# Last mixer: two output chunks rounded and split in earlier steps of the heads, the third behind them

**Trace summary.** How to read it: one execution, slowest core, us unless ns; L and a number is a source line. 1 busy time by engine, 2 the same in 40 slices (tenths; PEclk the granted TensorE clock), 3 DMA queues, 4 the chain that set the end, 5 groups by cost and what they waited for, 6 DMA issues and landing times.

```text
span 1825.9 us, 30773 instructions
## 1 busy us (share of the span) xinstructions
PE 1683.9 (92%) x12733; PEld 1348.3 (74%) x12733; DVE 936.8 (51%) x1542; ACT 691.7 (38%) x1029; POOL 49.3 (3%) x53
## 2 busy tenths in 40 slices
PE   6998999887888878899999999999999999899998
PEld 6987866555555545788888778887888888568887
DVE  4786451111111111766668666666666666446665
ACT  5444451011110101544463264445444444444443
POOL 2000000000000000200001300000000000000000
PEclk9999999899999998999999999999999999699999
DMA  9634369999999999555643036544565542125560
GB/s 305 202 140 152 116 231 422 429 428 429 428 429 428 428 428 402 189 178 188 207 153 124 1 116 206 172 173 161 184 206 172 173 159 96 46 71 179 187 207 23
DMA packets 167980, 409.51 MB, mean 224 GB/s; under 512 B 5351, under 2 KB 137598, under 8 KB 155628
## 3 DMA queue, kind: packets, MB, share of 16 engines
q1 hardware_dynamic: 166048, 404.54, 59.0%
q0 software_dynamic: 1632, 4.01, 0.8%
q10 hardware_dynamic: 236, 0.06, 0.0%
HBM read 407.54 MB, written 1.05 MB: 224 GB/s over the span
## 4 chain that ended last, share of the span: by engine, by line
PE 71%; DMA 19%; DVE 5%; ACT 3%; issue 1%; SPq 0%; ACTq 0%; DVEq 0%
PE bank L1077 18%; DMA odd_expert<-in_w_up_dram 15%; PE bank L558 10%; PE bank L560 9%; PE bank L559 9%; PE bank L1079 9%; DMA odd_expert<-in_w_gate_dram 4%; PE bank L888 3%; PE bank L1058 2%; PE bank L676 2%; PE bank L702 2%; DVE wlo L1712 1%; PE bank L913 1%; ACT whi L1267 1%; DVE x L1744 1%
## 5 line engine op out<-in xcount | busy, mean ns | idle before, releaser
L1077 PE MATMUL bank<-x,whi 128*128 128x512 f32 x1408 | 501.2, 400 | 6.5 <-DVE wlo L1712 5.2
L1079 PE MATMUL bank<-x,wlo 128*128 128x256 f32 x1408 | 395.7, 281 | 0.0
L1077 PEld LDWEIGHTS bank<-x,whi 128*128 128x128 f32 x1408 | 265.2, 188 | 74.8 <-DVE wlo L1712 5.9
L2212 DVE TENSOR_TENSOR wlo<-raw,whi 128x2048 fp32r<-128x2048 f32 x120 | 273.9, 2310 | 34.8 <-ACT whi L1571 29.2
L1079 PEld LDWEIGHTS bank<-x,wlo 128*128 128x128 f32 x1408 | 266.6, 189 | 1.5
L1571 ACT ACTIVATE whi<-raw 128x2048 fp32r<-128x2048 f32 x120 | 225.3, 1912 | 60.8 <-PE bank L560 60.8
L1712 DVE TENSOR_TENSOR wlo<-raw,whi 128x2048 fp32r<-128x2048 f32 x67 | 152.8, 2288 | 68.4 <-ACT whi L1267 67.4
L1267 ACT ACTIVATE whi<-raw 128x2048 fp32r<-128x2048 f32 x67 | 127.1, 1910 | 46.2 <-PE bank L560 40.5
L558 PE MATMUL bank<-whi,hh_hi 128*128 128x512 f32 x352 | 138.5, 394 | 0.0
L560 PE MATMUL bank<-wlo,hh_hi 128*128 128x512 f32 x352 | 137.7, 391 | 0.0
L559 PE MATMUL bank<-whi,hh_lo 128*128 128x512 f32 x352 | 137.2, 390 | 0.0
(11 more groups left out here) (317 smaller groups left out, 2330.7 us busy)
## 6 DMA issues: line engine op xcount, KB each, us to landing
raw<-in_ffn_w_gate_dram SPq DMA_DIRECT2D x44, 1024.0 KB, 5.3
raw<-in_ffn_w_up_dram SPq DMA_DIRECT2D x44, 1024.0 KB, 6.6
raw<-in_ffn_w_down_dram SPq DMA_DIRECT2D x44, 1024.0 KB, 6.1
raw<-in_w_gate_dram SPq DMA_DIRECT2D x16, 2048.0 KB, 20.9
raw<-in_w_up_dram SPq DMA_DIRECT2D x16, 2048.0 KB, 24.2
raw<-in_w_down_dram SPq DMA_DIRECT2D x16, 2048.0 KB, 24.4
odd_expert<-in_w_gate_dram SPq DMA_DIRECT2D x16, 2048.0 KB, 26.4
odd_expert<-in_w_up_dram SPq DMA_DIRECT2D x16, 2048.0 KB, 26.4
```

Source lines behind the costliest of these rows:

```text
L1077: pe.matmul(bank[:, :], hi[:, k, :], x_both[x][:, k, :, :].rearrange("p b n -> p (b n)"), start=k == 0, stop=False, skip_group_check=True)
L1079: mm = pe.matmul(bank[:, 0:TOK], lo[:, k, :], xhi[x][:, k, :], start=False, stop=k == KT - 1, skip_group_check=True)
L2212: dve.tensor_tensor(wlo[:, c0_ % SPLIT, :], raw[:, c0_ % RAW, :], whi[:, c0_ % SPLIT, :].bitcast(F32), ALU.subtract).then_inc(lo_ready, 1)
```

**Old kernel.**

| what | value |
|---|---|
| median of 3 runs | 1825.83 us (1824.98 to 1826.5) |
| profiled execution | 1827.89 us, its span 1825.9 us |
| PE busy | 1683.9 us, 92% of the span |
| DVE busy, ACT busy | 936.8 us (51%), 691.7 us (38%) |
| mean granted TensorE clock | 0.968 |
| one rounding (ACT L1267), one split (DVE L1712), mean | 1910 ns, 2288 ns |
| the slice of the span with the lowest granted clock | slice 35 of 40, 6 tenths |

**Reference program.**

```python
q, k, v = split(rms_norm(x) @ b_w_in)            # 12 heads of 64, and 4 memory queries
q, k = partial_rope(rms_norm(q)), partial_rope(rms_norm(k))
s = einsum('bhqd,bhkd->bhqk', q, k) * 64 ** -0.5  # causal, one block of 256 keys
o = einsum('bhqk,bhkd->bhqd', softmax(s), v)
m = memory_attention(q_mem, mem_k, mem_v)         # 4 heads over 256 memory rows
x = x + concat(o, m) @ w_o                        # the output product
```

**Patch.** On ScalarE (first hunk) and VectorE (second hunk) chunk c0+10 is now handled in step 2 in place of step 3, c0+11 in step 5 in place of step 6, and c0+12, which was handled in step 6, falls to the call behind the heads (`round_to(c0 + 16)`, `split_to(c0 + 16)`). Copies of the value chunks stay in steps 3 and 6. PE's order is not touched.

```diff
             def beside_heads(step):
+                if step == 2:
+                    round_to(c0 + 11)
                 if step == 3:
                     values(1)
-                    round_to(c0 + 11)
+                if step == 5:
+                    round_to(c0 + 12)
                 if step == 6:
                     values(2)
-                    round_to(c0 + 13)
 
             attend([CAUSAL_W] * 12 + [512] * 4, 0, range(8), beside_heads)
             round_to(c0 + 16)
@@
             def beside_heads(step):
                 if step == 0:
                     scaled(6, qm_t[1])
-                if step == 3:
+                if step == 2:
                     split_to(c0 + 11)
-                if step == 6:
-                    split_to(c0 + 13)
+                if step == 5:
+                    split_to(c0 + 12)
 
             attend([CAUSAL_W] * 12 + [512] * 4, 0, range(8), beside_heads)
             split_to(c0 + 16)
```

**Outcome.** New time over old: 0.9965, so close to no change.

| what | before | after |
|---|---|---|
| median | 1826.58 us (10 runs) | 1820.92 us (10 runs, 1819.22 to 1822.96) |
| ratio, 95% interval | | 0.9965 [0.9954, 0.9975] |
| profiled execution, its span | | 1822.07 us, 1820.1 us |
| mean granted clock | | 0.970 |

The kernel is faster by 0.35%, about 6 us. That is much less than forecast (1803 us), and outside the range given (1798 to 1818 us).

What follows compares the result with a forecast made beforehand. PE was taken to bound the mixer, waiting for other engines only in a few places. 10 us to the eighth step plus 14 us from the clock held in later heads sum to 24 us: 1803 us, range 1798 to 1818 us.

Steps and rivals of the forecast that it cites:

- The first early chunk: Step 4 of the heads: wait shrinks to about 0.6 us (gain 1.8), second value chunk at full clock (gain about 1.1).
- The second early chunk: Its rounding and split run beside the second value chunk; about 0.7 us of 5.6 us wait remains in steps 7 and 8.
- The size of the gain in steps 7 and 8: Heads, steps 7 and 8: about 0.7 us of 5.6 us wait remains, half-clock products run at full; gain 7 us.
- The sum to the eighth step: Mixer up to step 8 of the heads: gains of 1.8, about 1.1 and 7 us, given as 10 us.
- The clock: Later heads: without a long gap full clock holds; seven steps and tail take about 23 us, 37 before, 14 less.
- The rival of the prediction: Heads: sparse work lets the clock fall anyway, 10 us of gain are left, time 1816 us; no separate chance given.
- The third chunk behind the heads: Behind the heads: it needs 1.9 + 2.3 us, PE wants it only after two outer chunks of 5.4 us; no wait.
- The way to a slower kernel: Clock falls among heads, stays low through output product: gives back 10 us, costs 22, about 1838 us; chance of slower 0.03.

**Why the prediction missed: a split that was not beside its chunk, and the clock behind it.**

The main cause of the small gain is a single wait of TensorE of 1.52 us in step 7 of the heads. It came from VectorE's order, and behind it TensorE's clock fell to half for all later heads but their very end, which cost about 13.5 us. The forecast was 1803 us, the sum being 24 us; the change measured 1820.92 us, ratio to the kernel before 0.9965 [0.9954, 0.9975]. With VectorE's split of chunk c0+11 put ahead of the subtraction that it stood behind, and nothing else altered, the kernel took 1805.21 us, ratio 0.9875 [0.9854, 0.9897]. The stretch from the scores of head 1 to the output product took 75.6 us before, 68.4 us with the change and 51.8 us with the split ahead, 23.7 us less than before.

Point by point:

- The first early chunk, rounded and split beside the first value chunk. Forecast: the wait of step 4 falls from 2.36 to 0.6 us and the second value chunk runs at full clock, 2.9 us in sum. The wait became 0.57 us, and all up to the end of the value chunks took 4.4 us less: 1.8 of the wait, 1.2 of the value chunk (7.1 to 5.9 us), and 1.4 of heads' products behind that wait, which had run at half clock before (3.05 us from 1544.76 to 1547.81 us) and run at full now (1.64 us); the prediction had no term for them. With this chunk alone moved the kernel took 1823.55 us, ratio 0.9974 [0.9964, 0.9983].
- The second early chunk. Here the prediction failed, in the sentence that the change puts one rounding and its split beside each value chunk, and in the 0.7 us of wait that it left for steps 7 and 8. ScalarE's rounding did run beside the chunk, at 1548.4 us. VectorE's split did not: it stands behind a subtraction on the output of finished heads, which waits for a copy of ScalarE. In step 5 that copy stands behind the one of head 3's turned probabilities, which PE makes only when it is through the value chunk. VectorE was idle 5.21 us and split at 1553.69 us, which held the maximum of head 6 until 1555.89 us. PE waited 1.52 and 0.67 us, 2.19 in place of 0.7. The account of VectorE's order, that a split in `beside_heads` comes behind the scaling, left out this subtraction: in odd steps from 5 on it stands between the two, in the same loop. The Trainium skill, "TensorE: Matmul & The Clock Gate", under "Architectural detail", calls ScalarE and VectorE "strict FIFO"; the 5.21 us of idle time with a split whose input was there since 1550.3 us agree.
- The size of the gain in steps 7 and 8. Forecast: 7 us, 4.9 of waits and 2.1 of products back at full clock. The change gained 3.0 us: 3.4 of waits, less 0.5 as more of the products ran at half clock. With the split ahead the gain was 6.0 us, with 5.0 of waits and 1.0 of products, so that the products were sized 1.1 us too high even with the order put right. The sum to the eighth step, forecast as 10 us, was 7.4 us in the change (4.4 and 3.0) and 10.5 us with the split ahead.
- The clock. Forecast: it holds if no long gap comes, and the later heads take 23 us in place of 37, 14 us less. It did not hold: they took 38.1 us against 37.8 before. That the wait was the reason in this kernel, and not the sparse work of the heads by itself, is shown twice. With the split ahead, the waits of step 7 shrank to one of 0.58 us and the later heads took 24.7 us at a granted clock of 1.00, about 13 us less than before. And with six matmuls of zeros given to PE in just the 1.52 us wait, with VectorE's order left as in the change, they took 24.5 us, and the kernel 1807.32 us, ratio 0.9885 [0.9865, 0.9905]. The price of the clock in these heads is thus about 13.5 us. The Trainium skill, "TensorE: Matmul & The Clock Gate", under "HAM oscillation — how this bites in real kernels", tells of waits of about 3 to 5 us between bursts of matmuls that put TensorE back to the lower of its two levels (1.2 of 2.4 GHz). The trace agrees on the level, with a granted clock of 0.50; the wait that did it here is shorter, 1.52 us with 0.67 us behind it, and the measurement decides.
- The rival of the prediction, in which the clock falls anyway and 10 us are left (1816 us), had the right state of the clock but the wrong reason for it, and its 10 us were 2.6 too many: the waits of 2.19 us and what hung on them were sized too low, and 7.4 us are what the change has without the clock. The later heads took 0.2 us more, and the traced execution began the stretch 1.55 us later, which leaves about 5.7 us; the two profiled executions differ by 5.8.
- The third chunk behind the heads: no wait, as forecast. Its split ended at 1603.7 us, needed at about 1611 us. The way to a slower kernel, a low clock through the output product, did not come: the granted clock was 1.00 from 1598 us on. It also carries weight: with the split ahead but the third chunk back in step 6, the waits were 2.37 and 1.61 us, the clock fell, and the kernel took 1822.31 us, ratio 0.9958 [0.9944, 0.9973].

What is left open: how much wait the clock bears. A single 0.58 us with 0.2 to 0.4 us in some later steps was borne to the end of the heads, and so was 0.67 us twice, about 9 us apart, in the kernel with zeros; 1.52 us with 0.67 us behind it was not. Nothing between was tried. One profiled execution, told in the last section, lost the clock behind 0.35 us, so the size of a wait is not the whole rule.

**What to carry to other kernels.**

Work that is to be hidden beside a long product must be checked in the full order of its engine, not only against the engine that it feeds: here one instruction of 0.42 us ahead of it, which could not run until that very product was done, cost the whole hiding. Nor was TensorE's idle time the price of the wait in these heads: 1.5 us of wait cost about 13.5 us of half clock behind it. Where the cause can't be removed, a few matmuls of zeros in the wait are a cheap test, and here nearly as good a remedy (1807 against 1805 us, with intervals that overlap).

**What the runs showed of the hardware that was not expected.**

At half clock, heads that kept PE busy without a gap (12.00 of 12 us) did not bring the clock back for about 37 us; it came back only near the end of the heads, where the scores (64-row matmuls) were over and 128-row turnings and value products were left, at about 1596 us in the changed kernel. In the four traces with half clock in the later heads it came back about 2.5 to 5 us behind the last scores; no run changed the scores to test whether they are the reason. At full clock the same kind of work held it, although waits of 0.2 to 0.7 us lay in it. So in this kernel what keeps the full clock and what restores it are not the same.

The fall does not always need a wait of this size. In the profiled execution of the kernel with the third chunk back in step 6, the clock fell at the start of the heads already. Its matmuls there, and the window:

```profile
1529.44 0.66 PE L1215 MATMUL bank<-cst,arena 128*128 128x128 f32 x4 [0.35 <-DVE arena L2355]
1530.03 3.19 PE L676 MATMUL bank<-arena 64*128 64x128 f32 x8
```

```profile
1530.00:1534.00 4.00, 3.85 (x13) 2.45 (x13) 3.53 (x11) 2.17 (x9) 0.00 (x0) 0.54 0.24 80
```

The one wait just ahead of the fall is of 0.35 us. The kernel with the split ahead has 1.00 there, with the same instructions and waits of 0.35 and 0.62 us. The half clock took 2.5 us more, until the first value chunk had restored the full one. Why this execution differs there isn't known; only one execution of each kernel was profiled. A short stretch of sparse work can thus lose the clock with hardly a wait, so the two experiments show that this wait was what lost it in the changed kernel, and not that a wait is always needed.
